# Value products over whole weight tiles, one PSUM bank for each head group, and a new order on TensorE

**Profile.** One profiled execution on the slowest core, in us unless ns is written; L12 is line 12 of the kernel. 1 busy time (PEld: TensorE's weight loads), 2 busy tenths in 40 slices (PEclk: granted clock), 3 DMA queues, 4 the chain that ended last, 5 costly groups with the idle time before them and its releaser, 6 DMA issues.

```text
span 270.4 us, 5094 instructions; the slowest of 8 cores (268.4 to 270.4 us)
## 1 busy us (share of the span) xinstructions
PE 248.3 (92%) x1796; PEld 217.2 (80%) x1796; DVE 195.5 (72%) x392; ACT 156.8 (58%) x489; POOL 143.4 (53%) x168
## 2 busy tenths in 40 slices
PE   8578999998999999988999999976978999999975
PEld 3377998985878999978989999966857776768865
DVE  0459779423789999968999999997994777662431
ACT  4446986264274478539998653868763746461210
POOL 2294364919994024756531784811899894952000
PEclk9979999999999999999999999997997999999979
DMA  6999125450004540461433607996000006000002
GB/s 163 312 328 321 56 78 169 153 161 0 1 2 155 155 159 0 138 175 33 146 136 93 219 13 168 215 289 231 0 1 2 0 2 233 1 2 0 4 0 78
DMA packets 16555, 29.70 MB, mean 110 GB/s; under 512 B 1169, under 2 KB 13329, under 8 KB 15506
## 3 DMA queue, kind: packets, MB, share of 16 engines
q1 hardware_dynamic: 16528, 29.38, 35.9%
q10 hardware_dynamic: 2, 0.00, 0.0%
HBM read 28.86 MB, written 0.52 MB: 109 GB/s over the span
## 4 chain that ended last, share of the span: by engine, by line
PE 56%; DVE 22%; ACT 8%; POOL 6%; DMA 4%; issue 2%; SPq 0%; POOLq 0%; ACTq 0%
PE ps L1274 15%; PE ps L1448 8%; PE ps L1270 8%; DVE selmask L1049 8%; PE ps L1422 6%; PE ps L1437 5%; PE ps L1393 5%; DMA w_raw<-in_w_narrow 4%; PE ps L1314 2%; ACT w_high L775 2%; PE ps L1233 2%; DVE x_in L995 2%; POOL w_low L696 2%; POOL ssq L664 1%; DVE w_low L1007 1%
## 5 line engine op out<-in xcount | busy, mean ns | idle before, releaser
L696 POOL TENSOR_TENSOR w_low<-w_raw,w_high 128x512 fp32r<-128x512 f32 (+1 forms) x36 | 50.8, 1411 | 12.6 <-DVE w_high L1000 9.5
L1274 PE MATMUL ps<-w_high,ht_parts 128*128 128x256 f32 (+1 forms) x384 | 51.5, 288 | 0.0
L1274 PEld LDWEIGHTS ps<-w_high,ht_parts 128*128 128x128 f32 x384 | 47.9, 196 | 0.1
L1049 DVE TENSOR_SCALAR_CACHE_REDUCE selmask<-score,topk_state 128x1024 bf16<-128x1024 f32 x33 | 44.0, 1334 | 0.9
L663 POOL TENSOR_SCALAR ssq<-ssq 128x1 f32<-128x1 f32 (+2 forms) x24 | 10.5, 439 | 42.7 <-ACT va L796 32.6
L762 ACT ACTIVATE junk<-ps 128x64 bf16<-128x64 f32 (+2 forms) x74 | 16.9, 245 | 23.5 <-PE ps L1274 22.7
L1274 PE MATMUL ps<-w_low,ht_parts 128*128 128x256 f32 (+1 forms) x192 | 26.5, 281 | 1.1 <-POOL w_low L696 1.1
L1274 PEld LDWEIGHTS ps<-w_low,ht_parts 128*128 128x128 f32 x192 | 24.3, 192 | 1.2 <-POOL w_low L696 1.2
L973 ACT ACTIVATE attention<-ps 128x512 f32<-128x512 f32 (+2 forms) x29 | 15.7, 564 | 14.0 <-PE ps L1437 13.9
L664 POOL TENSOR_TENSOR ssq<-ssq,minus_half 128x1 f32<-128x1 f32 (+2 forms) x24 | 20.6, 859 | 2.5
L1274 PE MATMUL ps<-w_high,hq_parts 128*128 128x256 f32 (+1 forms) x160 | 21.6, 288 | 0.0
(11 more groups left out here) (191 smaller groups left out, 564.6 us busy)
## 6 DMA issues: line engine op xcount, KB each, us to landing
w_raw<-in_w_chunks SPq DMA_DIRECT2D x16, 1024.0 KB, 5.9
x_in<-in_x SPq DMA_DIRECT2D x8, 512.0 KB, 13.3
attention<-in_lines SPq DMA_DIRECT2D x8, 256.0 KB, 7.0
w<-in_w_cmp SPq DMA_DIRECT2D x1, 1024.0 KB, 5.0
wo_raw<-in_w_chunks SPq DMA_DIRECT2D x1, 1024.0 KB, 5.6
w_raw<-in_w_narrow SPq DMA_DIRECT2D x1, 896.0 KB, 9.5
attention<-in_lines SPq DMA_DIRECT2D x4, 192.0 KB, 6.8
x_in<-in_xq SPq DMA_DIRECT2D x1, 512.0 KB, 10.9
```

The lines of the kernel that those rows point to most:

```text
L696: nc.gpsimd.tensor_tensor(lo.bitcast(F32R), raw, hi, ALU.subtract).then_inc(s_wlo_pool, 1)
L1049: link(nc.vector.tensor_scalar(selmask[:, :], score, at, start, op, ALU.add, accum_out=into))
L1274: last = mm(bank[:, 0:w.shape[1]], h.bitcast(F32R), w, start=begin, stop=end)
```

**Old kernel.**

| | us |
|---|---|
| median of 3 runs (272.42 to 274.89) | 272.79 |
| the profiled execution's own time | 272.16 |
| its span on the slowest core (core 7) | 270.4 |
| TensorE busy | 248.3 (92%) |
| VectorE busy | 195.5 (72%) |
| ScalarE busy | 156.8 (58%) |
| GpSimd busy | 143.4 (53%) |
| granted TensorE clock, core 7 | 0.974 |

**Computes.**

```python
h = rms_norm(x, norm_g[l])
proj = h @ w_in[l]
...
# head group A: indexer scores, top-256 keys per token, softmax, product with the values
o = jnp.einsum('bqgrk,bqkgd->bqgrd', p.astype(v_sel.dtype), v_sel)
...
# head group B: three branches (c compressed, s selected, w window), each its own keys and values
o_c = jnp.einsum('bqgrc,bcgd->bqgrd', p_c.astype(v_c.dtype), v_c)
o_s = jnp.einsum('bqgrn,bqgnd->bqgrd', p_s.astype(v_sel.dtype), v_sel)
o_w = jnp.einsum('bqgrs,bsgd->bqgrd', p_w.astype(vw.dtype), vw)
o = gb[..., 0:1] * o_c + gb[..., 1:2] * o_s + gb[..., 2:3] * o_w
...
y = jnp.concatenate([o_a * jax.nn.silu(z_a), o_b * jax.nn.silu(z_b)], axis=-1)
x = x + y @ w_out[l]
```

**Patch.** Every value product now takes all 128 columns of the values, both groups', as weights. Half of its result (the other group's values with this group's probabilities) is never read: bank 6 holds group 0's sum, of which partitions 0 to 63 count, and bank 7 group 1's, of which 64 to 127 count. Both mixers use the same two banks one after the other, so the first product of mixer A waits until `y.1` has read them, and `y` is two VectorE operations of 64 partitions each. A chunk boundary is set at the first block of mixer A, the order has transposes and value products in pairs, and two kinds of waits that others already cover are left out.

```diff
@@ -190,16 +190,16 @@
 ATTENTION = """
...
-qk.18 dscale.16 pv.12 qk.19 low.pool.O2.2 qk.20 t.15 dscale.17 low.pool.O2.3 pv.13 t.16 select.6 pv.14 dscale.18
-qk.21 qk.22 t.17 pv.15 dscale.19 t.18 pv.16 pscale.20 qk.23 dscale.21 low.pool.O3.0 t.19 dscale.22 qk.24 qk.25
-dscale.23 pv.17 tv.20 pv.18 dscale.24 t.21 low.pool.O3.1 pv.19 qk.26 low.pool.O3.2 low.pool.O3.3 tv.22 dscale.25
-t.23 pv.20 qk.27 qk.28 t.24 dscale.26 pv.21 qk.29 pscale.27 pv.22 t.25 pv.23 y.1 qk.30 t.26 pv.24 pscale.28 t.27
-pv.25 ylow.1 tv.28 pv.26 outb.0 dscale.29 outb.1 t.29 pv.27 qk.31 t.30 pv.28 dscale.30 pv.29 dscale.31 tv.31 pv.30
-t.32 y.0 pv.31 ylow.0 pv.32
...
+qk.18 dscale.16 t.15 qk.19 low.pool.O2.2 qk.20 pv.12 dscale.17 low.pool.O2.3 pv.13 t.16 select.6 t.17 dscale.18
+qk.21 qk.22 pv.14 pv.15 dscale.19 t.18 t.19 pscale.20 qk.23 dscale.21 low.pool.O3.0 pv.16 dscale.22 qk.24 qk.25
+dscale.23 pv.17 tv.20 t.21 dscale.24 pv.18 low.pool.O3.1 pv.19 qk.26 low.pool.O3.2 low.pool.O3.3 tv.22 dscale.25
+t.23 pv.20 qk.27 qk.28 pv.21 dscale.26 t.24 qk.29 pscale.27 t.25 pv.22 y.1 pv.23 qk.30 t.26 t.27 pscale.28 pv.24
+ylow.1 outb.0 pv.25 tv.28 t.29 dscale.29 pv.26 outb.1 pv.27 qk.31 t.30 dscale.30 tv.31 pv.28 dscale.31 pv.29 t.32
+pv.30 y.0 pv.31 ylow.0 pv.32
 """
@@ -495,7 +495,7 @@
         blocks = [(n, b) for n, job in enumerate(jobs) for b in range(-(-job_width(job) // P))]
         chunks = []
         for block in blocks:
-            if not chunks or len(chunks[-1]) == 4 or block[0] >= chunks[-1][0][0] + 2:
+            if not chunks or len(chunks[-1]) == 4 or block[0] >= chunks[-1][0][0] + 2 or block == (FIRST_A, 0):
                 chunks.append([])
             chunks[-1].append(block)
         last_chunk = {b[0]: k for k, c in enumerate(chunks) for b in c}
@@ -541,13 +541,14 @@
             b = "csw".index(br)
             return eng.tensor_scalar(probs, probs, rsum[:, n:n + 1], gateT[:, r, g, b:b + 1], ALU.mult, ALU.mult)
 
-        def sum_bank(m):
-            return ps[:, 7 - m, :]
+        def sum_bank(g):
+            return ps[:, 6 + g, :]
 
         att_turns = [e for e in events if e[0] in ("t", "out_b")]
         y_done = {e: n + 1 for n, e in enumerate(e for e in events if e[0] == "y")}
 
-        last_pv = {m: max(last_chunk[n] for n in range(N_JOBS) if mixer[n] == m) + 1 for m in range(2)}
+        last_pv = {(m, g): max(last_chunk[n] for n in range(N_JOBS) if (mixer[n], jobs[n][2]) == (m, g)) + 1
+                   for m in range(2) for g in range(NG)}
 
         def att_bank(e):
             return ps[:, 4 + att_turns.index(e) % 2, :]
@@ -561,6 +562,11 @@
                     prob_ready(pe, n)
                 else:
                     pe.wait_ge(s_addb, n + 1)
+
+        def copied_for_bank(k):
+
+            at = att_turns.index(("t", k)) + 2
+            return at < len(att_turns) and events.index(att_turns[at]) < events.index(("pv", k))
 
         def h_tile(t, part):
 
@@ -1182,13 +1188,16 @@
                 elif what == "y":
 
                     done = y_done[what, n]
-                    dve.wait_ge(s_pv, last_pv[n])
                     if done > 1:
                         dve.wait_ge(s_yhi, done - 1)
                         dve.wait_ge(s_ylo, done - 1)
-                    nc.vector.tensor_tensor(y_full.rearrange("p h (r j) -> p h r j", r=NR),
-                                            sum_bank(n).rearrange("p (r h j) -> p h r j", r=NR, h=HG),
-                                            zT[:, n, :, :].rearrange("p h (r j) -> p h r j", r=NR), ALU.mult).then_inc(s_yf, 1)
+                    for g in range(NG):
+                        dve.wait_ge(s_pv, last_pv[n, g])
+                        heads = slice(g * HD, (g + 1) * HD)
+                        last = nc.vector.tensor_tensor(y_full[heads].rearrange("p h (r j) -> p h r j", r=NR),
+                                                       sum_bank(g)[heads].rearrange("p (r h j) -> p h r j", r=NR, h=HG),
+                                                       zT[heads, n, :, :].rearrange("p h (r j) -> p h r j", r=NR), ALU.mult)
+                    last.then_inc(s_yf, 1)
                 elif what == "y_low":
                     dve.wait_ge(s_yhi, y_done["y", n])
                     nc.vector.tensor_tensor(yT[:, n, 1, :, :].bitcast(F32R), y_full, yT[:, n, 0, :, :],
@@ -1429,7 +1438,7 @@
                     if n == 0:
                         pe.wait_ge(s_ta, all_read)
                         pe.wait_ge(s_td, dve_turns(len(turns)))
-                    for job in sorted({job for job, _ in chunks[n]}):
+                    for job in sorted({job for job, b in chunks[n] if b == 0}):
                         job_scaled(pe, job)
                     att_free(pe, (what, n))
                     for q, (job, b) in enumerate(chunks[n]):
@@ -1438,14 +1447,17 @@
                                          soft[job % N_SOFT][:, b * P:b * P + keys], eye)
                     last.then_inc(s_t, 1)
                 elif what == "pv":
-                    prob_ready(pe, n)
+                    if not copied_for_bank(n):
+                        prob_ready(pe, n)
                     for q, (job, b) in enumerate(chunks[n]):
                         br, r, g = jobs[job]
+                        if b == 0 and opens[job] and br == "a":
+                            pe.wait_ge(s_yf, y_done["y", 1])
                         nb = -(-job_width(jobs[job]) // P)
                         keys = N_C if br == "c" else P
-                        v = vc[:, g, :] if br == "c" else \
-                            {"a": va, "s": vs, "w": vw}[br][:, first_key(jobs[job]) // P + b, g * HD:(g + 1) * HD]
-                        last = mm(sum_bank(mixer[job])[g * HD:(g + 1) * HD, r * P:(r + 1) * P], v,
+                        v = vc[:, :, :].rearrange("p g d -> p (g d)") if br == "c" else \
+                            {"a": va, "s": vs, "w": vw}[br][:, first_key(jobs[job]) // P + b, :]
+                        last = mm(sum_bank(g)[:, r * P:(r + 1) * P], v,
                                   probT[0:keys, n % N_PT, q * P:(q + 1) * P], start=(b == 0 and opens[job]),
                                   stop=(b == nb - 1 and closes[job]), skip_group_check=True)
                     last.then_inc(s_pv, 1)
```

More of the change, by code:

```diff
@@ L192 @@
 qk.0 qk.1 dscale.0 qk.2 qk.3 pscale.1 t.0 high.act.O0 dscale.2 qk.4 qk.5 t.1 pscale.3 qk.6 low.pool.O0.0 t.2
[L193 to L196, removed]
-qk.18 dscale.16 pv.12 qk.19 low.pool.O2.2 qk.20 t.15 dscale.17 low.pool.O2.3 pv.13 t.16 select.6 pv.14 dscale.18
-qk.21 qk.22 t.17 pv.15 dscale.19 t.18 pv.16 pscale.20 qk.23 dscale.21 low.pool.O3.0 t.19 dscale.22 qk.24 qk.25
-dscale.23 pv.17 tv.20 pv.18 dscale.24 t.21 low.pool.O3.1 pv.19 qk.26 low.pool.O3.2 low.pool.O3.3 tv.22 dscale.25
-t.23 pv.20 qk.27 qk.28 t.24 dscale.26 pv.21 qk.29 pscale.27 pv.22 t.25 pv.23 y.1 qk.30 t.26 pv.24 pscale.28 t.27
-pv.25 ylow.1 tv.28 pv.26 outb.0 dscale.29 outb.1 t.29 pv.27 qk.31 t.30 pv.28 dscale.30 pv.29 dscale.31 tv.31 pv.30
-t.32 y.0 pv.31 ylow.0 pv.32
+pscale.4 qk.7 t.3 pv.0 low.pool.O0.1 low.pool.O0.2 pv.1 t.4 pscale.5 select.1 qk.8 low.pool.O0.3 t.5 pv.2 dscale.6
+pv.3 low.pool.O1.0 select.2 t.6 qk.9 qk.10 pscale.7 t.7 dscale.8 low.pool.O1.1 pv.4 select.3 pv.5 t.8 low.pool.O1.2
+t.9 pv.6 qk.11 pscale.9 qk.12 select.4 pv.7 t.10 qk.13 qk.14 t.11 pscale.10 pv.8 low.pool.O1.3 dscale.11 pv.9 t.12
+pscale.12 select.5 qk.15 t.13 pv.10 dscale.13 qk.16 qk.17 low.pool.O2.0 pv.11 t.14 dscale.14 pscale.15 low.pool.O2.1
+qk.18 dscale.16 t.15 qk.19 low.pool.O2.2 qk.20 pv.12 dscale.17 low.pool.O2.3 pv.13 t.16 select.6 t.17 dscale.18
[4 more added lines that the diff above has]
+pv.30 y.0 pv.31 ylow.0 pv.32
 """
```

**After the run.** The changed kernel takes 275.91 us (median of 11 runs, 274.64 upwards) where the kernel before, run beside it, takes 272.42 us. That lies just above the range of the prediction.

A forecast was written before the change was run, and what follows sets the result against it. From 203.9 us to the end TensorE's own time was taken as the limit. Added 6.1 us less saved 6.7 us gave -0.6 us, so 272.2 us, with a range of 269.3 to 275.6.

The forecast's parts named there:

- the end: Behind the last product, the last y as two operations instead of one: 0.6 us longer.
- the new order: Transposes and value products in pairs: the turns they remove are free with whole tiles, so given nothing.
- what whole tiles save on balance: Value products on TensorE: turns saved, 6.7 us, against overlap lost, 4.1 us; 2.6 us saved.
- Turns between tile widths: TensorE weight loads after 204 us: 48 gaps of 0.17 us, 8.2 us, less 1.5 kept; 6.7 us saved.
- The lost overlap of the two groups: Mixed chunks of value products: 8 loads take 0.85 us instead of 0.43; 4.1 us added.
- The wait for `y.1`: TensorE, first product of A behind last of B: waits for both operations of y.1, some 1.4 us.
- The way to 276 us: VectorE reaches y.1 late, last transposes wait for their scaled job: some 3 us; slower by over 1% had chance 0.17.

**Why the prediction was wrong.**

The prediction was 272.2 us, a change of -0.6 us; the kernel became 1% slower, 275.91 beside 272.42 us, or 2.7 us by the ratio. It had the right terms but failed in two: it left the clock out of the end (0.6 us forecast, 1.8 measured), and it gave the new order nothing (0.5%, 1.4 us). A third, what whole tiles save on balance, was too large (2.6 us forecast, 1.6 measured). The three misses add up to 3.6 us, where forecast and result lie 3.3 us apart. In what follows `y.1` is VectorE's gating of mixer B's sum in front of the first products of mixer A, and `y.0` that of mixer A's sum before the last projection.

**The main cause.** Sharing the two banks between the mixers, with the two-part `y` and the chunk boundary that go with it, cost more than the whole tiles gave. With the new order in both, a kernel with a bank for each mixer and 64-column tiles has a ratio to the kernel before of 1.0047, and one with shared banks, two-part `y` and the same 64-column tiles 1.0158: 1.1%, or 3.0 us. In the traces of the kernel before and the changed one this cost is a wait of 1.46 us for `y.1` and an end that is 1.8 us longer. (The second kernel also lacks the waits that the change leaves out; they were not taken apart from the banks.) Whole tiles then take 0.6% (1.6 us) off, down to the changed kernel's 1.0099. The order adds the rest: 0.5% when it is changed alone, and 0.5% again when the changed kernel is given the old order (1.0049 for 1.0099).

**Turns between tile widths, 0.17 us each: right in kind, a little too dear.** The forecast took 48 of them out and kept 1.5 us for the compressed branch, 6.7 us saved. The gaps before the value products' weight loads went from 5.2 us in 28 to 0.2 us in one, and the gaps of 0.17 us after them went too; the compressed branch kept about 2.3 us (12 changes to or from its 63-key tiles, 0.2 us each). From start to start a turn costs about 0.15 us: in the kernel before four transposes in front of a turn take 0.58 us (240.10 to 240.68, core 7), in the changed one eight without a turn take 0.87. The Trainium skill says under "Key Properties" in "TensorEngine Tiling (Array Packing)" that changing the tiling mode drains TensorE. The traces agree: a gap of 0.17 us at each change of width, and none such where whole-tile transposes, value products and logits follow each other.

**The lost overlap of the two groups, 4.1 us: right in kind.** A chunk with both groups takes 0.43 us for its 8 loads with 64 columns, and 8 loads of whole tiles take 0.89 from start to start. The forecast's balance of the saved turns and the lost overlap was 2.6 us saved. In the new order, with only the width changed, whole tiles saved 1.6 us (ratios 1.0158 and 1.0099). When tiles and banks were changed and the old order kept, the stretch from the start of attention (near 183 us) to `y.1` fell from 57.2 to 55.1 us, but 0.4 us of these 2.1 is work moved behind `y.1` and up to 0.9 us a higher clock. The same section of the Trainium skill says that different tiles can load weights and multiply in parallel; the 0.43 us agree.

**The wait for `y.1`, 1.4 us: right.** The first product of mixer A waits until `y.1` has read the shared banks. It measured 1.46 us, and with 64-column tiles 1.38. With 0.7 us of it filled by other work the stretch from `y.1` to `y.0` fell from 20.2 to 19.4 us on every core, so it costs in full; the five runs of that kernel (1.0091, 1.0056 to 1.0125) are too few to show it in the time.

**The end, 0.6 us: wrong by a factor of three.** The second half of `y.0` was sized nearly right (1.39 us for the two, 0.69 for the one before; TensorE's idle time 2.33 for 1.53 us). What the forecast left out is what TensorE does after it: on all eight cores it began the last projection at 1.2 GHz, and the projection took 7.4 to 7.5 us in place of 6.0. From `y.0` to the end it is 12.4 us, 10.6 before. With 16 matmuls put into that idle time, the changed kernel gave 11.0 us, a projection of 6.0 on every core, and a ratio of 1.0036 in place of 1.0099. With `y` split in the kernel before, and nothing else, five of eight cores fell and the kernel was 0.67% slower, so no whole tile is needed for it. The Trainium skill, "TensorE: Matmul & The Clock Gate", section "What's actually happening", says that the clock gate follows how busy TensorE has lately been and halves the clock when it idles; the rows agree, 0.50 behind the long idle time and 1.00 behind the short one, though not on every core: behind 2.2 to 2.3 us the clock fell on 29 of 40. The row that could have warned was in the profile of before: its profiled core 7 was the one core whose projection already took 7.5 us, and its page shows the clock at 7 tenths in that slice.

**The new order, "I give them nothing" (the pairs of transposes and value products): wrong.** They cost 0.5% either way. With 64-column tiles the new order adds 1.1 us of waits before `y.1` (5.54 to 6.65 us). With whole tiles it adds no waits there, but in the profiled executions 3.8 us at half speed (4.3 to 8.1 us a core between 182 and 216 us). Over all executions the difference is 1.3 us, worth up to 0.7 of the 1.4 us lost; the rest, and which wait sets off the fall, is open.

**The way to 276 us: its number came true by luck.** The forecast had a slower case of 276 us, in which `y.1` comes late and the last transposes wait for their scaled job. In the changed kernel TensorE waits once between `y.1` and `y.0`, for `y.1` and as long as forecast, on each of the eight cores. The time was lost elsewhere.

**What to carry to other kernels.**

Before a short idle time of the limiting engine is lengthened, price what the engine does next, not only the idle time: 0.8 us more of it made the end 1.8 us longer here, the greater part of that through the clock. If the gap can't go, matmuls whose result nobody reads can fill it. And when a change frees one resource by sharing another (here a PSUM bank for two sums), look for the reader who must now finish before the next writer starts, and put independent work between the two.

**What the runs showed of the hardware.**

Over all profiled executions the fall at the last projection sorts by TensorE's idle time before it: with 0.59 us none of 8 cores fell, with 1.53 us one of 16 (the kernel before and the new order alone), with 2.2 to 2.3 us 29 of 40. Among cores with the same idle time some fall and some do not, and since the slowest core sets the time, one core in eight can be enough to lose 1.4 us.

A 63-key tile among 128-key tiles costs about 0.2 us on each side in start-to-start times, with no idle time marked in the weight loads; such turns are seen only by taking the differences of starts.
